# State space computed by channel, early loads of the output projection, adding scatters and paired expert rows

### What does this kernel compute?

```python
a_cs = jnp.cumsum(a, axis=-1)                       # a = dt * A, by chunk
decay = jnp.exp(jnp.where(causal, a_cs[..., :, None] - a_cs[..., None, :], -jnp.inf))
cb = jnp.einsum("bclgn,bcsgn->bcgls", Cc, Bc)
y_diag = jnp.einsum("bcgels,bcsgep->bclgep", cb[:, :, :, None] * decay, x)
chunk_states = jnp.einsum("bclgn,bcgel,bclgep->bcgepn", Bc, jnp.exp(a_cs[..., -1:] - a_cs), x)
state = state * jnp.exp(a_cs[..., -1]) + chunk_states       # chunk after chunk
y_off = jnp.einsum("bclgn,bcgepn,bcgel->bclgep", Cc, prev_state, jnp.exp(a_cs))
y_ssd = rmsnorm((y_diag + y_off + xh * d_skip) * silu(z), ssd_norm_g)
merged = sigmoid(g_attn) * (y_attn @ w_br_attn) + sigmoid(g_ssd) * (y_ssd @ w_br_ssd)
x = x + merged @ w_out
h = rmsnorm(x, norm_ffn_g)
x = x + sum over the token's 2 experts of gate * ((silu(h @ w1[e]) * (h @ w3[e])) @ w2[e])
out = rmsnorm(x, final_g)
```

### What was edited?

The running sums of the decays are made while the first projection runs and stored to HBM as rows; in the state space a DMA spreads a chunk's rows over all partitions, GpSimd puts a huge number above the diagonal, and ScalarE takes one exponential for each head with the token's own sum as its bias. The products have channels on the partitions (no transposes back), the skip term is a product with a diagonal matrix, and GpSimd adds the squares. Two rows of w_out and the router's weights are loaded during the merge. x2 is stored to sum_rows, the experts' outputs are weighed by their slot's gate (worked out in the routing in three bf16 parts) and added to sum_rows by adding scatters, each of which waits for the one before. w1 and w3 are loaded with two neighbouring rows on a partition (one piece of 4 KB where there were two of 2 KB), and w2 in the same way by one DMA in place of two; x and g are turned with every other column to match. The finish loads sum_rows (4 MB) at once. The semaphores are cleared before the state space and no longer after the output projection.

```diff
+    def sum_up(self, pe, ps, tri, ones):
+        pe.wait_ge(self.vec, 6)
+        flat = self.a_tok[:, :, :].rearrange("p t h -> p (t h)")
+        pe.matmul(ps[:, 6, 0:P], tri, flat, start=True, stop=True)
+        pe.matmul(ps[:, 6, P:2 * P], ones, flat, start=True, stop=True).then_inc(self.summed, 1)
+
+    def turn_rows(self, pe, ps, ident):
+        pe.wait_ge(self.vec, 8)
+        pe.transpose(ps[:, 7, 0:P], self.neg_cs[:, :, :].rearrange("p t h -> p (t h)"), ident).then_inc(self.rows_turned, 1)
...
+            def load_rows(n):
+                s = n % RING
+                if n >= RING:
+                    sp.wait_ge(decay_done, 4 * (n - RING) + 4)
+                sp.dma_start(row_sums[:, s, :, :].rearrange("p h l -> p (h l)"),
+                             a_rows[n:n + 1].rearrange("a h l -> a (h l)").to_broadcast([P, H * P])).then_inc(rows_loaded[s], DMA)
...
+            def mask_rows(n):
+
+                s = n % RING
+                pool.wait_ge(rows_loaded[s], DMA * (n // RING + 1))
+                for q in range(4):
+                    heads = slice(q * QUARTER, (q + 1) * QUARTER)
+                    pool.affine_select(out=row_sums[:, s, heads, :], in_=row_sums[:, s, heads, :], compare_op=ALU.is_ge,
+                                       fill=-MASKED, base=0, pattern=[[0, QUARTER], [1, P]],
+                                       channel_multiplier=-1).then_inc(masked, 1)
...
+            def scale_state(n):
+                pool.wait_ge(state_done, n)
+                pool.wait_ge(past_ready, n)
+                pool.tensor_tensor(state[:, :, :], state[:, :, :], per_head(chunk_decay, n), ALU.mult).then_inc(state_scaled, 1)
+
+            def sum_squares(n):
+                pool.wait_ge(gated_squared, n + 1)
+                pool.tensor_tensor(gated_sq[:, 0:4, :], gated_sq[:, 0:4, :], gated_sq[:, 4:8, :], ALU.add).then_inc(halved, 1)
+                pool.wait_ge(halved, 2 * n + 1)
+                pool.tensor_tensor(gated_sq[:, 0:2, :], gated_sq[:, 0:2, :], gated_sq[:, 2:4, :], ALU.add).then_inc(halved, 1)
+                pool.wait_ge(halved, 2 * n + 2)
+                pool.tensor_tensor(square_sum[:, chunk(n)], gated_sq[:, 0, :], gated_sq[:, 1, :], ALU.add).then_inc(square_summed, 1)
...
+            def decays(n):
+                s = n % RING
+                if n >= RING:
+                    act.wait_ge(y_ready, n - RING + 1)
+                for h in range(H):
+                    if h % QUARTER == 0:
+                        act.wait_ge(masked, 4 * n + h // QUARTER + 1)
+                    ins = act.activation(decay[:, s, h, :], row_sums[:, s, h, :], ACT.Exp, bias=neg_cs[:, n, h:h + 1], scale=-1.0)
+                    if h % QUARTER == QUARTER - 1:
+                        ins.then_inc(decay_done, 1)
+
+            def grown(n):
+                s = n % RING
+                act.wait_ge(grow_loaded[s], 2 * DMA * ((n - 1) // RING + 1 if s else n // RING))
+                act.activation(grow[:, s, :, :], grow[:, s, :, :], ACT.Exp, scale=-1.0).then_inc(grow_done, 1)
...
+            def weigh(n):
+
+                s = n % RING
+                dve.wait_ge(cb_ready, n + 1)
                 for q in range(4):
-                    dve.wait_ge(decay_done, 4 + 4 * n + q + 1)
+                    dve.wait_ge(decay_done, 4 * n + q + 1)
                     heads = slice(q * QUARTER, (q + 1) * QUARTER)
                     dve.tensor_tensor(decay[:, s, heads, :], decay[:, s, heads, :],
-                                      spread(cb_masked[:, s, q * GROUPS // 4, :], [P, QUARTER, P], 1), ALU.mult).then_inc(m_done, 1)
-
-            def sum_squares(n):
-                dve.wait_ge(gated_squared, n + 1)
-                dve.tensor_reduce(square_sum[:, ds(n * P, P)], gated_sq[:, :, :].rearrange("p b l -> p l b"), AX.X,
-                                  ALU.add).then_inc(square_summed, 1)
-
-            def step(n, s, after):
-                if after:
-                    front_x(n + 1, 1 - s)
-                    front_m(n + 1, 1 - s)
-                dve.wait_ge(off_ready, n + 1)
-                if not (isinstance(n, int) and n == 0):
-                    dve.wait_ge(y_turned, n)
-                dve.tensor_tensor(y_tok[:, :, :], y_off.rearrange("p (h d) -> p h d", h=H), per_head(grow_in, n),
-                                  ALU.mult).then_inc(off_scaled, 1)
-                dve.wait_ge(off_scaled, n + 1)
-                dve.wait_ge(y_parts, RING + n + 1)
-                dve.tensor_tensor(y_tok[:, :, :].rearrange("p h d -> p (h d)"), y_in,
-                                  y_tok[:, :, :].rearrange("p h d -> p (h d)"), ALU.add).then_inc(y_added, 1)
-                dve.wait_ge(state_scaled, n + 1)
+                                      spread(cb[:, q * GROUPS // 4, :], [P, QUARTER, P], 1), ALU.mult).then_inc(m_done, 1)
+
+            def scale_past(n):
+                s = n % RING
+                dve.wait_ge(past_ready, n)
+                dve.wait_ge(grow_done, n)
+                dve.tensor_tensor(y_past[:, :, :].rearrange("p b l -> p (b l)"), past,
+                                  grow[:, s, :, :].rearrange("p b l -> p (b l)"), ALU.mult).then_inc(past_scaled, 1)
+
+            def add_state(n):
                 dve.wait_ge(gain_ready, n + 1)
-                dve.tensor_tensor(state[:, :, :].rearrange("p h d -> p (h d)"), y_off,
-                                  state[:, :, :].rearrange("p h d -> p (h d)"), ALU.add).then_inc(state_done, 1)
-                if not (isinstance(n, int) and n == 0):
-                    sum_squares(n - 1)
-                dve.wait_ge(y_turned, n + 1)
-                dve.wait_ge(skip_done, 1 + n + 1)
-                dve.wait_ge(gated_done, RING + n)
-                dve.tensor_tensor(y_sum[:, :, :].rearrange("p b l -> p (b l)"), y_in,
-                                  skip[:, :, :].rearrange("p b l -> p (b l)"), ALU.add).then_inc(y_done, 1)
-
-            front_x(0, 0)
-            front_m(0, 0)
-            steps(dve, step)
-            sum_squares(CHUNKS - 1)
+                flat = state[:, :, :].rearrange("p h d -> p (h d)")
+                if n == 0:
+                    dve.tensor_copy(flat, past).then_inc(state_done, 1)
+                else:
+                    dve.wait_ge(state_scaled, n)
+                    dve.tensor_tensor(flat, past, flat, ALU.add).then_inc(state_done, 1)
+
+            def gate(n):
+                s = n % RING
+                dve.wait_ge(y_ready, n + 1)
+                if n > 0:
+                    dve.wait_ge(past_scaled, n)
+                    dve.tensor_tensor(y_sum, y_sum, y_past[:, :, :].rearrange("p b l -> p (b l)"), ALU.add).then_inc(y_added, 1)
+                    dve.wait_ge(y_added, n)
+                dve.wait_ge(z_loaded[s], DMA * (n // RING + 1))
+                dve.tensor_tensor(gated[:, :, chunk(n)], y_sum.rearrange("p (b l) -> p b l", b=XB), z_chunk[:, s, :, :],
+                                  ALU.mult).then_inc(gated_done, 1)
...
+            scale_x(0)
+            weigh(0)
+            for n in range(CHUNKS):
+                if n > 0:
+                    scale_past(n)
+                if n + 1 < CHUNKS:
+                    scale_x(n + 1)
+                    add_state(n)
+                    weigh(n + 1)
+                gate(n)
...
+            def from_past(n):
+                pe.wait_ge(state_done, n)
+                for b in range(XB):
+                    last = pe.matmul(ps[:, 6 + b // 4, (b % 4) * P:(b % 4 + 1) * P], state[:, 2 * b:2 * b + 2, :].rearrange("p h d -> p (h d)"),
+                                     xbc[:, XB + GROUPS + b * GROUPS // XB, chunk(n)], start=True, stop=True)
+                last.then_inc(past_ready, 1)
+
+            def state_gain(n):
+                s = n % RING
+                pe.wait_ge(b_done, n + 1)
+                pe.wait_ge(x_scaled, n + 1)
+                if n > 0:
+                    pe.wait_ge(past_scaled, n)
                 for g in range(GROUPS):
                     heads = slice(g * H // GROUPS, (g + 1) * H // GROUPS)
-                    last = pe.matmul(ps[:, 6 + g, :], chan[:, s, XB + GROUPS + g, :],
-                                     state[:, heads, :].rearrange("p h d -> p (h d)"), start=True, stop=True)
-                last.then_inc(off_ready, 1)
-                if after:
-                    front_seg(n + 1, 1 - s)
-                pe.wait_ge(m_done, 4 * n + 4)
-                pe.wait_ge(y_done, 1 + n)
-                for h in range(H):
-                    last = pe.matmul(y_in[:, h * HP:(h + 1) * HP], decay[:, s, h, :], x_dt[:, s, h, :], start=True, stop=True)
-                last.then_inc(y_parts, 1)
-                pe.wait_ge(off_scaled, n + 1)
-                for g in range(GROUPS):
-                    heads = slice(g * H // GROUPS, (g + 1) * H // GROUPS)
-                    last = pe.matmul(ps[:, 6 + g, :], b_tok[:, s, g, :],
```

(174 more changed lines are left out.)

460 lines of the change are left out of this document (222 added, 238 removed).

### Where does the old version spend its time?

One profiled execution on the slowest core, in us unless ns is written; L12 is line 12 of the kernel. 1 busy time (PEld: TensorE's weight loads), 2 busy tenths in 40 slices (PEclk: granted clock), 3 DMA queues, 4 the chain that ended last, 5 costly groups with the idle time before them and its releaser, 6 DMA issues. The chain is left out here.

```text
span 1926.4 us, 20195 instructions
## 1 busy us (share of the span) xinstructions
PE 1668.2 (87%) x7766; PEld 1337.1 (69%) x7766; DVE 1108.5 (58%) x1038; ACT 866.3 (45%) x928; POOL 410.5 (21%) x235
## 2 busy tenths in 40 slices
PE   6999997889888998677799889649999999999950
PEld 5788886767677786444478668548888888888840
DVE  5100013555555565588653243379998888888836
ACT  5221113545454332222231132147887777777833
POOL 2122124222230421454333100011111111111100
PEclk9999998999989999787799989769999999999985
DMA  4222311000111210110323142369999999999935
GB/s 144 88 96 91 99 55 25 24 20 22 44 45 33 55 44 11 27 29 22 91 87 100 62 145 87 136 219 361 384 388 378 378 375 378 373 374 378 367 127 220
DMA packets 197672, 307.29 MB, mean 160 GB/s; under 512 B 28480, under 2 KB 98112, under 8 KB 197584
## 3 DMA queue, kind: packets, MB, share of 16 engines
q1 hardware_dynamic: 184336, 274.61, 41.1%
q0 software_dynamic: 9216, 16.80, 2.3%
q10 hardware_dynamic: 4032, 14.68, 1.9%
HBM read 285.03 MB, written 37.78 MB: 168 GB/s over the span
## 5 line engine op out<-in xcount | busy, mean ns | idle before, releaser
L2270 DVE TENSOR_TENSOR weights_lo<-weights_raw,weights_hi 128x2048 fp32r<-128x2048 f32 x192 | 436.4, 2291 | 70.2 <-ACT weights_hi L2211 67.4
L2211 ACT ACTIVATE weights_hi<-weights_raw 128x2048 fp32r<-128x2048 f32 x192 | 366.0, 1920 | 132.2 <-DMA weights_raw<-in_w 75.3
L249 PE MATMUL ps<-h_hi,w_hi 128*128 128x512 f32 x768 | 312.8, 407 | 1.2 <-PEq L692 1.2
L249 PE MATMUL ps<-h_lo,w_hi 128*128 128x512 f32 x768 | 307.8, 401 | 0.0
L249 PE MATMUL ps<-h_hi,w_lo 128*128 128x512 f32 x768 | 306.9, 400 | 0.0
L409 POOL TENSOR_TENSOR w_lo<-w_raw,w_hi 128x1024 fp32r<-128x1024 f32 x48 | 117.1, 2440 | 386.0 <-ACT w_hi L405 385.5
L249 PEld LDWEIGHTS ps<-h_hi,w_lo 128*128 128x128 f32 x768 | 146.8, 191 | 36.1
L249 PEld LDWEIGHTS ps<-h_hi,w_hi 128*128 128x128 f32 x768 | 147.4, 192 | 33.6 <-issue 1.3
L249 PEld LDWEIGHTS ps<-h_lo,w_hi 128*128 128x128 f32 x768 | 147.2, 192 | 31.8
L2339 PE MATMUL ps<-weights_hi,x_hi 128*128 128x512 f32 x512 | 161.7, 397 | 0.0
L2339 PE MATMUL ps<-weights_lo,x_hi 128*128 128x512 f32 x512 | 158.9, 392 | 0.0
(11 more groups left out here) (312 smaller groups left out, 2920.8 us busy)
## 6 DMA issues: line engine op xcount, KB each, us to landing
weights_raw<-in_w SPq DMA_DIRECT2D x384, 512.0 KB, 7.0
w_raw<-in_w_in SPq DMA_DIRECT2D x48, 512.0 KB, 3.9
gate<-gate_rows SPq DMA_DIRECT2D x16, 512.0 KB, 4.2
y_tile<-y_rows SPq DMA_DIRECT2D x8, 1024.0 KB, 8.0
gate_rows<-stage ACTq DMA_DIRECT2D x10, 512.0 KB, 2.6
x_all<-in_x SPq DMA_DIRECT2D x8, 512.0 KB, 7.1
silu_z<-stage ACTq DMA_DIRECT2D x8, 512.0 KB, 2.6
z_chunk<-silu_z SPq DMA_DIRECT2D x8, 512.0 KB, 4.1
```

Of the source, the lines that this page charges most:

```text
L249: ins = pe.matmul(out[n], a, b[n], start=opens, stop=closes)
L2211: act.activation(weights.hi[:, s, :, :], weights.raw[:, r, :, :], ACT.Copy).then_inc(w_hi_done[s], 1)
L2270: dve.tensor_tensor(weights.lo[:, s, :, :], weights.raw[:, r, :, :], weights.hi[:, s, :, :].bitcast(F32), ALU.subtract).then_inc(w_lo_done ...
```

### How long did it take before?

| what | us |
|---|---|
| median of 3 runs | 1923.06 (1921.79 to 1924.86) |
| the profiled execution | 1928.23, its span 1926.4 |
| state space, first instruction to last square sum | 771 to 955 |
| merge | 957 to 1103 |
| output projection | 1104 to 1235 |
| routing | 1237 to 1263 |
| experts, first split to last scatter's issue | 1265 to 1859 |
| finish, from the first instruction after the experts | 1868 to 1926 |

### What happened to the run time?

Change in run time: -4.3%.

The changed kernel takes 1838.42 us (median, 1837.03 to 1843.08), the kernel before 1923.94 us beside it: the ratio is 0.9565, 95% interval 0.9551 to 0.9578.

| stage | before us | after us | difference | forecast |
|---|---|---|---|---|
| up to the last step of the convolution | 769.6 | 764.5 | -5.1 | 0 |
| state space | 185.7 | 112.5 | -73.2 | -50 |
| merge | 148.0 | 146.5 | -1.5 | 0 |
| output projection | 134.2 | 122.3 | -11.9 | -7 |
| routing | 25.9 | 29.6 | +3.7 | +4 |

What follows compares the result with a forecast made beforehand. VectorE was taken to bound the state space, with TensorE nearly full and DMA engines full in the experts. 46 + 4 + 7 + 6 - 4 - 3 + 26 = 82 us saved, 78 kept: 1845 us, range 1822 to 1868 us.

Steps and rivals of the forecast that it cites:

- two terms of the sum: State space, 46 us saved plus 4 us from its prologue; experts, 6 us saved less 3 us for the last two scatters.
- 15.5 us a chunk with 6 to 7 us for the four products: State space: VectorE 13 to 14 us a chunk, including 6 to 7 us of cb products; 15.5 us with hand-overs.
- 5 us were forecast: State space prologue: saves about 5 us, some given back by the moved semaphore clear; 4 us in the sum.
- The forecast of 8 times 5.8 us: State space: eight chunks, each 5.8 us shorter, from 21.3 to 15.5 us, 46 us saved.
- held back 4 us: Whole sum: 78 of 82 us kept, since TensorE's granted clock in the state space, already 0.84, may fall.
- 6 us faster, less 3 us at their tail: Experts: longer pieces per row return 6 us of TensorE's gaps; the last two scatters, one after the other, cost 3 us.
- their serial end: End of the experts: the last two adding scatters now run one after the other, 3 us lost.
- strongest way to the other side: Experts: adding scatters in full DMA engines slow the weights by 15%, 90 us, ending at 1940 us; slower overall: chance 0.02.
- The paired rows: Experts' weight loads: longer pieces per row can return only TensorE's gaps, taken as 6 us saved.
- The routing, forecast 4 us longer: Routing: gate parts put about 4 us of VectorE work ahead of the indices, 4 us lost.
- The finish: End of the kernel: 4 MB loaded at once, no additions, stores directly behind; 58 us becomes 32 us, 26 us saved.
- The output projection: Output projection: merged_lo waited for gain_row; early loads should save about 7 us.

### Why the time came out as predicted, and where the steps missed

The kernel went from 1923.94 to 1838.42 us (ratio 0.9565, interval 0.9551 to 0.9578); 1845 us with a range of 1822 to 1868 us had been predicted. The total lies in the range by luck as much as by insight: two terms of the sum missed by 23 and 30 us in opposite directions, and they cancelled.

**The main cause is the state space, which went from 185.7 to 112.5 us, 73.2 of the 91.1 us by which the span fell.** The two stretches, first before, then after: length, busy time of PE, PEld (TensorE's weight loads), DVE (VectorE), ACT and POOL, granted clock, DMA share, GB/s.

```profile
769.60:955.30 185.70, 130.67 (x564) 84.06 (x565) 136.53 (x101) 44.48 (x61) 86.65 (x33) 0.79 0.11 32
```

```profile
764.50:877.00 112.50, 93.06 (x634) 65.23 (x635) 72.09 (x79) 57.35 (x154) 51.65 (x63) 0.91 0.55 159
```

That it is bound by VectorE, and gains most, was right: VectorE's busy time there went from 136.5 to 72.1 us, and 42 us of these 64 are the products of decay and cb (62.2 us before, 20.1 us after, all chunks together). The size was wrong. The prediction counted 15.5 us a chunk with 6 to 7 us for the four products; the trace shows 11.9 us and 2.47 us. The products were taken at the best speed seen in the trace of the kernel before (5.96 us for four), as if that were VectorE's own. It was not: in the kernel before both operands came from SBUF while GpSimd read SBUF too. The four products that took 9.48 us from 900.35 us on had these beside them, and the longest single product of the kernel before took 4.094 us, about as long as the last of the three:

```profile
900.60 2.36 POOL L1245 TENSOR_TENSOR skip<-chan,d_col 128x1024 f32<-128x1024 f32 x1
902.92 2.34 POOL L1248 TENSOR_TENSOR state<-state,chunk_decay 128x1024 f32<-128x1024 f32 x1
905.23 4.05 POOL L1238 TENSOR_TENSOR a_spread<-a_tok,tri 128x2048 f32<-128x2048 f32 x1
```

With an extra GpSimd multiplication of 3.61 us beside the products, the changed kernel took 1838.9 us with cb in PSUM (2.47 us for four) and 1855.3 us with cb in SBUF (6.98 us for four); the state space took 112.2 and 133.0 us. With cb in SBUF and no extra GpSimd work the kernel took 1837.6 us. So in the changed kernel either is enough: an order of work in which GpSimd seldom meets the products, or cb in PSUM. These are single runs. The kernel before with cb in PSUM alone was not run, so how much of the 73.2 us that alone would give is open; 20.8 us of the stage is what the conflict costs when it is put back, with less GpSimd work beside the products than before.

The 73.2 us lie in three places. The first product now comes 9.5 us after the last convolution step, not 20.7 us: 11.2 us, where 5 us were forecast, since GpSimd no longer builds a_spread ahead of it (it had waited 11.7 us for d_col, and needed 7.17 us for the first two). From the first chunk's products to the last chunk's it is 82.3 us, not 131.3: 49.0 us. From there to the end of the stage it is 20.7 us, not 33.7: 13.0 us. The forecast of 8 times 5.8 us also took the kernel before at 21.3 us for every chunk, while its seven steps were 18.8 us in the mean (the first 9.2 us, the second 18.0 us) and are 11.8 us now. This error made the forecast larger and the one in the products made it smaller.

The prediction held back 4 us since TensorE's granted clock (0.84 in the middle of the stage) might fall. It rose: in the middle of the stage it is 1.00, the level of 2.4 GHz, with TensorE busy for 18.9 to 20.0 us of each 20 us, against 13.9 to 17.3 us before. What the clock gave to this stage was not tried.

**The experts were forecast 6 us faster, less 3 us at their tail and thus 3 us faster with it; they are 27 us slower.** The step that failed is that the adding scatters cost only their serial end. The prediction named the true mechanism as its strongest way to the other side, DMA engines already full that have to read and write the rows, and put 90 us on it; it cost 30 us. With scatters that write and do not add, the stage went from 631.2 to 600.9 us and the kernel to 1811.99 us. At the end of the stage the add costs the 3 us that were forecast (11.8 us from the last scatter's issue, 8.9 us without the add). The other 27 us lie ahead of it. The add keeps the 16 engines busy for 23 us more (67 against 44 us for gathers and scatters), in a stage in whose middle their busy share is 0.96 to 1.02; and with the add full engines move less (366 and 356 GB/s in two stretches of 50 us, 388 and 379 without it). That the 23 us make up most of the 27 us is argued from these figures. Issuing the gathers an expert earlier took all but the first of TensorE's waits for them away and gave back only 5.7 us of the stage. The rest is not told apart further. The Trainium skill, "DMA: Bandwidth & Descriptors", section "SDMA does more than copy", lists the add as a work of units inside the DMA engines that reduces two streams; this trace agrees in that the engines' time for the same 16.8 MB rises from 44 to 67 us.

**The paired rows** did what was forecast, a few microseconds: with rows one by one, and w2 in loads of 512 KB, the kernel took 1849.68 us, 11.3 us more, and the stage 7.1 us more. Their gain is hidden under the loss by the add. The routing, forecast 4 us longer, is 3.7 us longer.

**The finish** was forecast 26 us shorter and is 30.1 us shorter (58.8 to 28.7 us). Half the bytes to load, all loads issued in 5.16 us and one VectorE pass in place of three are right as steps. What the adding scatters make possible at the end of the kernel is thus at most 30 us, and they cost 30 us in the experts; taken together they gain next to nothing here. How much of the 30.1 us the finish would have gained without them was not run.

**The output projection** was forecast 7 us shorter and is 11.9 us shorter. Early gain and router weights took away the wait in front of the second tile (23.4 us after the merge's end before, 16.7 us now), 6.7 us. Another 1.1 us is the step into the routing, from the last router logits to its first VectorE operation (2.8 us before, 1.7 us now), a step from which the change takes a clearing of semaphores; that this is the reason was not tried. Where the other 4 us come from, the granted clock of the stage (0.89 before, 0.93 after) or the loads of x, was not tried.

**The rest**, 5.1 us ahead of the state space, is within what the runs differ by: in seven traces of the changed kernel and its variants the attention ends up to 6 us apart.

### What carries over to other kernels?

Before VectorE's rate in a trace is taken as its own, look at what GpSimd does in the same microseconds: four products with two SBUF inputs took 6 to 9.5 us here beside GpSimd operations and 2.5 us alone, and one operand in PSUM, or another order, removes the difference. An add inside a DMA is paid in DMA engine time (23 us more here), so ask whether the stage it falls into has that time to spare; here the finish became 30.1 us shorter, and the add took 30.3 us from the stage that streams the weights. Whether it costs less in a stage with idle DMA engines was not run. Forecast each stage apart and compare each apart: a total within 7 us hid two misses of 23 and 30 us. And count steps from the whole stage, not from one of them: the chunk of 21.3 us was among the longest, and the mean was 18.8 us.

### What did the runs show that was not expected?

- One product of 128x512 float32 takes 0.68 us on VectorE with both operands in SBUF as with one in PSUM (median 686 and 681 ns); the place costs nothing until GpSimd reads SBUF too, and then a single product takes up to 3.947 us.
- GpSimd is slowed as well: its four affine selects take 4.20 us in all beside such products and 2.40 us alone.
- The queue of the gathers and the adding scatters needs 67 us of all 16 engines for 16.8 MB, and 44 us without the add. If the gathers' part, half of the bytes, is unchanged at about 22 us, the scatters' went from 22 to 45 us; that split is an estimate.
- Weights in pieces of 4 and 8 KB need 512 us of the engines, in pieces of 2 and 4 KB 534 us, for the same 195 MB. An expert has six waves of 1 MB, four of w1 and w3 and two of w2 (32 experts, 201 MB), and not the 12 that the description of the kernel before gives.
